# A hybrid decoder step on one core: the filler runs of the RWKV part's TensorE program are cut to other lengths

## What was changed

Eight calls inside the inverse go from `run(4)` to `run(5)`, and the call behind the mean's head sums from `run(20)` to `run(12)`. Nothing else changes; the sum of steps is the same. The position in `fill` at each call, before and after:

| call | steps given out before | after |
|---|---|---|
| start of the inverse | 18 | 18 |
| end of the inverse | 50 | 58 |
| ahead of the chain, run(4) | 55 to 59 | 63 to 67 |
| end of the chain | 75 | 83 |
| behind `s8_done`, run(10) | 79 to 89 | 87 to 97 |
| behind the mean's sums | 89 to 109 | 97 to 109 |
| end | 128 | 128 |

```diff
                     each(4, of(n_d), of(t_d), inv_mm, crossed=(1, 0))
-                    run(4)
+                    run(5)
...
                     each(2, of(t2), of(inv), inv_mm, crossed=(0, 1), keep=True)
-                    run(4)
+                    run(5)
...
                     each(2, of(t_d), of(inv), inv_mm, crossed=(1, 0), keep=True)
-                    run(4)
+                    run(5)
...
                     each(2, of(x2), of(inv), inv_mm, crossed=(0, 1), keep=True)
-                    run(4)
+                    run(5)
                     for n in range(2):
...
                         each(4, of(inv), lambda c: eye2, inv_mm, crossed=(1, 0))
-                        run(4)
+                        run(5)
...
                         each(2, of(n_d), of(t2), inv_mm, crossed=(0, 1))
-                        run(4)
+                        run(5)
...
                     head_sums(y_t, 4, mean_done)
-                    run(20)
+                    run(12)
                     pe.wait_ge(s8_next.sem, s8_next.at(i, 1))
```

## The computation

```python
h = _rms_norm(x, norm_pre[l])
z = h @ w_in[l]                        # all projections, N_COLS wide
# RWKV-7 branch, 32 heads of 64, per token:
sa = einsum('nhvk,nhk->nhv', S, a_t)
S = S * w_t + sa[..., None] * b_t + v_t[..., None] * k_t
y = einsum('nhvk,nhk->nhv', S, r_t)
# y - mean, / sqrt(var), * lnx_w + lnx_b, + bonus, * silu(za)
# GLA branch, 4 heads, chunks of 64
m = sigmoid(ga) * oa + sigmoid(gb) * ob
x = x + _rms_norm(m @ w_out[l], norm_post[l])
```

## The kernel as it stood

| | us |
|---|---|
| median of three runs (lowest, highest) | 2988.94 (2987.89, 2996.24) |
| profiled execution | 2991.96 |
| its span | 2990.4 |
| TensorE busy in it (share) | 2876.0 (96%) |
| VectorE busy | 1737.1 (58%) |
| ScalarE busy | 1072.0 (36%) |
| mean granted TensorE clock | 0.987 |

### One profiled run, no edit

The page is one execution under the profiler, slowest core; times in us unless marked ns, Lnnn a source line. Parts: engine busy times, 40 slices in busy tenths (PEclk is TensorE's granted clock), DMA queues, the critical chain, the costliest instruction groups (busy, mean ns, idle before and its releaser), DMA issues. The chain is left out here.

```text
span 2990.4 us, 78906 instructions
## 1 busy us (share of the span) xinstructions
PE 2876.0 (96%) x33575; PEld 2701.6 (90%) x33575; DVE 1737.1 (58%) x2594; ACT 1072.0 (36%) x1818; POOL 405.4 (14%) x812
## 2 busy tenths in 40 slices
PE   7999999999997999999999999999999999997997
PEld 6998998998986899899999999999999999996997
DVE  5455544636635576576675675675675665765323
ACT  4332432424322243243243343243343343343332
POOL 5001001001004022021021021021121120121000
PEclk9999999999998999999999999999999999998998
DMA  5224324324323222132132132222222222222522
GB/s 162 77 71 142 108 57 155 109 57 155 108 85 122 60 75 74 45 88 73 46 84 73 51 81 68 58 74 67 67 74 66 67 74 62 71 73 96 161 85 92
DMA packets 368508, 255.29 MB, mean 85 GB/s; under 512 B 19380, under 2 KB 347568, under 8 KB 366256
## 3 DMA queue, kind: packets, MB, share of 16 engines
q1 hardware_dynamic: 342560, 184.18, 22.6%
q0 software_dynamic: 25600, 66.02, 7.0%
HBM read 212.69 MB, written 37.45 MB: 84 GB/s over the span
## 5 line engine op out<-in xcount | busy, mean ns | idle before, releaser
L204 PE MATMUL psum<-act_hi,w_hi 128*128 128x280 f32 (+1 forms) x4672 | 1423.7, 305 | 14.5 <-DVE w_lo L190 8.9
L206 PE MATMUL psum<-act_hi,w_lo 128*128 128x280 f32 (+1 forms) x4672 | 1363.4, 292 | 0.7 <-issue 0.7
L205 PE MATMUL psum<-act_lo,w_hi 128*128 128x280 f32 (+1 forms) x4672 | 1362.3, 292 | 0.3 <-issue 0.3
L204 PEld LDWEIGHTS psum<-act_hi,w_hi 128*128 128x128 f32 (+1 forms) x4672 | 880.7, 189 | 66.8 <-issue 36.4
L205 PEld LDWEIGHTS psum<-act_lo,w_hi 128*128 128x128 f32 (+1 forms) x4672 | 879.9, 188 | 5.1 <-issue 1.6
L206 PEld LDWEIGHTS psum<-act_hi,w_lo 128*128 128x128 f32 (+1 forms) x4672 | 879.6, 188 | 0.0
L190 DVE TENSOR_TENSOR w_lo<-raw,w_hi 128x1024 fp32r<-128x1024 f32 (+1 forms) x324 | 396.2, 1223 | 286.3 <-ACT w_hi L182 276.7
L182 ACT CAST w_hi<-raw 128x1024 fp32r<-128x1024 f32 (+1 forms) x324 | 339.5, 1048 | 32.4 <-DMA raw<-in_w_out_dram 15.0
L1701 POOL DMA_DIRECT2D out_s_rwkv_dram<-arena x128 | 77.5, 613 | 1320.6 <-ACT arena L1853 1160.8
L2173 PE MATMUL psum<-arena 64*64 64x64 f32 x9984 | 206.5, 223 | 21.0 <-issue 14.8
L2173 PEld LDWEIGHTS psum<-arena 64*64 64x64 f32 x9984 | 182.3, 134 | 46.5 <-issue 44.3
(11 more groups left out here) (342 smaller groups left out, 3510.1 us busy)
## 6 DMA issues: line engine op xcount, KB each, us to landing
raw<-in_w_in_dram SPq DMA_DIRECT2D x288, 512.0 KB, 4.3
arena<-in_state_gla_dram POOLq DMA_DIRECT2D x32, 512.0 KB, 5.1
out_s_gla_dram<-arena POOLq DMA_DIRECT2D x32, 512.0 KB, 3.3
raw<-in_w_out_dram SPq DMA_DIRECT2D x32, 512.0 KB, 4.6
ob_dram<-arena POOLq DMA_DIRECT2D x16, 280.0 KB, 3.2
arena<-ob_dram POOLq DMA_DIRECT2D x16, 280.0 KB, 4.8
m_dram<-arena POOLq DMA_DIRECT2D x16, 280.0 KB, 2.6
act_lo<-m_dram SPq DMA_DIRECT2D x1, 4200.0 KB, 16.7
```

The costliest lines, as they stand in the source:

```text
L204: pe.matmul(out, hi, act_hi[:, k, cols], start=(k == 0), stop=False)
L205: pe.matmul(out, hi, act_lo[:, k, cols], start=False, stop=False)
L206: mm = pe.matmul(out, lo, act_hi[:, k, cols], start=False, stop=(k == KT - 1))
```

## Measured

The kernel needs nearly the same time, 0.18% more.

The changed kernel takes 2996.26 us on the median (2991.59 to 2999.42 in 21 runs), the kernel before 2990.38 beside it (2984.86 to 2997.44 in 21 runs). The ratio is 1.0018 [1.0011, 1.0024]: 5.9 us slower, inside the 0.3% that had been named as no change. Forecast was +4, from 2988.94 to 2993. The profiled execution took 2996.3 us, with a span of 2994.8 us.

What follows compares the result with a forecast made beforehand. TensorE, busy 96% of the span, was taken as the bound. 2991.96 - 10.7 + 11.6 + 3.0 = 2995.9 us for the profiled execution, 2993 in the median's terms; range for 8 in 10: 2983 to 3003.

Steps and rivals of the forecast that it cites:

- The copies: ScalarE's and VectorE's copies in the inverse: already hidden, 0.8 us ahead of TensorE, so a fifth step gains 0.
- Part 1: Five steps for four in the inverse: fewer stops for want of instructions, -10.7 us, bounds -21.4 and 0.
- The 246 of the prediction: Instructions per fetched block of TensorE's list, taken as 67,150 products and weight loads over 273 packets.
- the two thirds: Inverse, turn 2: stops shrink by up to one step per run ahead, 2.0 of 3.1 us; 14 of 21.4 us.
- Part 2: Step 97, tenth of run(10): waits for VectorE's low part of tile 7, 0.77 us in 15 turns, +11.6, bounds 8.0 and 15.
- Part 3: Shorter cover behind the mean: run(12) and eight transposes still hide the path to the variance's sums, 0.
- Part 4: Last turn: eight steps move into the inverse, little is won back at the chain, +3.0 us, bounds 2 and 4.5.
- the clock: Last turn: with steps ending earlier, a few more products may run at TensorE's lower 1.2 GHz, 0 to 1.5 us.
- A: The forecast itself: gain in the inverse 6 to 16 us, time 2988 to 2998, chance 0.52.
- B: Instruction blocks are ahead again in the inverse and nearly all stops go: 2982, chance 0.18.
- C: Slower: nothing gained in the inverse, the wait at step 97 decides, 3003.5, chance 0.24.
- D: Stops in the inverse go and no wait comes at step 97: 2977, chance 0.06.

Runs made afterwards that it cites:

- e4: Kernel before with three steps instead of four in each of the inverse's eight runs and twelve instead of four ahead of the chain: 3080.07 us, ratio 1.0289.
- e6: Kernel before with 128 semaphore increments on TensorE's queue ahead of turn 0, nothing else: 3008.56 us, ratio 1.0051.
- e7: Kernel before with three steps instead of four in the inverse's eight runs and fourteen instead of six ahead of the inverse: 2989.78 us, ratio 0.9984.
- e10: Kernel before with ten steps instead of six ahead of the inverse and sixteen instead of twenty behind the mean, except last turn: 2972.80 us, ratio 0.9945.
- e1: Changed kernel with run(10) cut to run(9) and thirteen steps instead of twelve behind the mean's sums: 2988.22 us, ratio 0.9977 to the kernel before.
- e3: e1 with the last turn keeping four steps in each run of the inverse: 2986.20 us, ratio 0.9977 to the kernel before.
- e5: e3 with six steps instead of five in the inverse's first four runs, four in its last four, last turn unchanged: 2981.13 us, ratio 0.9959 to before.
- e9: e3 with ten steps instead of six ahead of the inverse, four in its last four runs, last turn unchanged: 2977.87 us, ratio 0.9957 to before.
- e2: Kernel before with twelve steps instead of four ahead of the chain and twelve instead of twenty behind the mean's sums: 3009.03 us, ratio 1.0050.

## Afterwards

### Why the prediction was right, and where its steps were off

**The copies, 0.** Right. No row of after names L1811 or the copies on VectorE as what TensorE waits for in the inverse; e4, where such a row appears, shows what it would have looked like.

**Part 1, -10.7.** The stops gave back 12.3 us in turns 0 to 14, the sum close to the value taken. What they are was right too: the blocks of 256 fit every kernel, and e6 moved the stops with the list. The 246 of the prediction came out low because it left out 1,683 instructions, mostly semaphore waits and increments: TensorE's list has 68,833, which is 269 blocks of 256 for the 273 packets. That a dense group "eats one block in about the time in which the next arrives" was too kind: 2.26 us against at least 3.3. And the 21.4 us taken for all stops were too many, since those of turns 0 to 14 before sum to 18.4; two thirds of these went. Against the Trainium skill's page "Runtime: NRT & Kernel Launch", section "Instruction fetch mechanics", the runs bear out the block of 256 and contradict that its fetch stays hidden here. But the picture behind the two thirds, that each stop shrinks by the steps ahead of it, did not hold. In turn 2 it gave 0.59, 0.47 and 0 us for what would be left. From start to start the three stops went from 1.20, 1.53 and 1.10 us to 0.46, 1.90 and none. The second grew, inside a run:

```profile
1226.56 0.29 PE L206 MATMUL psum<-act_hi,w_lo 128*128 128x280 f32 x1
1228.46 0.40 PE L204 MATMUL psum<-act_hi,w_hi 128*128 128x280 f32 x1 [1.61 <-issue]
```

And e7 and e10 show that steps ahead of the inverse do the same, so it isn't the place between two groups that counts. The term was right here as a sum whose single parts were not, and the half that was taken as its value was a choice, so its closeness is in part luck.

**Part 2, +11.6.** The wait came where it was named, behind `s8_done`, in all 15 turns, at 0.70 us instead of 0.77: 10.5 us. The step that was off is the way from VectorE's end to TensorE's start. I had taken 0.14 us from another wait; here it is 1954.89 - (1952.35 + 2.49) = 0.05. Its two bounds held. Its other half, that nobody gives the time back, isn't settled: removing the wait (e1) brought 4.7 us in the profiled stretch, where stops came back, and 12 us by the medians.

**Part 3, 0.** Right: no wait for the variance's square appeared.

**Part 4, +3.0.** The last turn became 3.5 us longer, by four terms. Up to the group behind the inverse's last run it is 2.39 us later: the eight steps' 3.1, less 0.7 of its own stops in the inverse (0.35 of them in the one that the table counts, the rest under 0.3 us), which I had left out. From there to the chain 0.45 us come back (0.46 predicted). The links up to the copy behind them take 7.98 us for 6.98, +1.0, where I had -0.1; and the group behind the chain (L2317) takes 1.69 us for 1.09, +0.6. So the term that was under-sized is the clock, 1.7 us where 0.5 had been added and 1.5 was the bound; the stops hid it. The last turn after, start of the chain and links:

```profile
2730.65 0.41 PE L2312 MATMUL psum<-arena 128*128 128x64 f32 x2 [0.55 <-DVE arena L2036]
...
2733.50 0.41 PE L2312 MATMUL psum<-arena 128*128 128x64 f32 x2 [0.54 <-DVE arena L2048]
2734.45 0.65 PE L2312 MATMUL psum<-arena 128*128 128x64 f32 x2 [0.54 <-DVE arena L2048]
2735.63 0.66 PE L2312 MATMUL psum<-arena 128*128 128x64 f32 x2 [0.54 <-DVE arena L2048]
2736.83 0.66 PE L2312 MATMUL psum<-arena 128*128 128x64 f32 x2 [0.54 <-DVE arena L2048]
2738.03 0.66 PE L2312 MATMUL psum<-arena 128*128 128x64 f32 x2 [0.54 <-DVE arena L2048]
```

and stretch by stretch (PE, PEld, DVE, ACT, POOL busy, clock, DMA share, GB/s):

```profile
2731.00:2733.00 2.00, 0.87 (x5) 0.59 (x4) 0.57 (x2) 0.00 (x0) 0.00 (x0) 1.00 0.70 190
2733.00:2736.40 3.40, 1.72 (x6) 1.29 (x6) 1.30 (x4) 0.00 (x0) 0.00 (x0) 0.72 1.13 324
2736.40:2740.00 3.60, 2.63 (x30) 2.38 (x32) 1.70 (x5) 0.00 (x0) 0.00 (x0) 0.50 1.04 397
```

From 2733.50 on the links take 0.95 us (to 2734.45) and 1.18, then 1.20 each. The clock falls to its lower level of 1.2 GHz within the chain, 3.8 us behind its start, where it fell behind it before (2736.3), 7.7 us behind its start. From 2731.00 to 2733.00, ahead of the fall, TensorE was busy 0.87 us of 2.00, in links that now have no steps. So "a link with no step takes 0.95" was true at full clock only. How early the clock falls differs between executions too. In e1, whose last turn is that of the changed kernel, it fell 1.9 us behind the start of the chain; with the last turn's steps in their old places it fell 5.5 to 7.7 us behind it, and so still within the last links in e3 and e7, where one of them takes 1.20 us. That it comes earlier with the steps gone fits all of these; that their absence is the cause is argued. In e3, e5 and e10, which leave the last turn as it was, it takes 111.1 to 111.4 us.

**The sum.** -12.3 + 10.5 + 3.5 is +1.7, the growth of the stretch. The profiled executions differ by 4.3 us, with 1.9 ahead of turn 0 and 0.7 behind the recurrence, of which I can say no more than that they move about as much from kernel to kernel. The medians differ by 5.9. In the prediction's terms the sum was +3.9; the three terms missed it by -1.6, -1.1 and +0.5, and both the 4.3 and the 5.9 hold time outside the recurrence, of which it said nothing.

**The rivals.** A stood. B (all stops go) is refuted for this change by 6.0 us that are left, but e9 comes near it (2.9 us). C is e2. D is refuted by the wait's 15 rows. What would beat both was in none of them: e10.

**What stays open.** What sets the pace of the blocks, and why a few stops are longer than the pattern (1.9 us in turn 2 after, 2.4 in e5). That steps ahead of the inverse help the stops inside it fits the spacing of the packets: with no two starts closer than 3.3 us, time that goes into long instructions ahead of the inverse lets the packets catch up before its dense groups begin. No run varies that spacing, so this stays a reading. The 5.1 us between the medians of e10 and e9 are not clear of noise: their five executions each overlap (2970.99 to 2980.57 and 2971.24 to 2978.22).

### What to carry to other kernels

Idle time of the bounding engine with no releaser, at a fixed distance in its instruction list, was here the list itself arriving too late: count instructions between such stops. A few long instructions ahead of a dense burst of short ones took two thirds of it away (e10), and ahead of the first burst they covered a wait of another engine as well. When filler is moved, go through every place where it has a wait of its own (each tile's first step) and each place where its end gives work to another engine, and ask what now stands in that engine's list ahead of what is needed: one step too early cost 0.70 us a turn here, and one tile's end behind another group 3.1 us a turn. Where the last turn has no filler to spare, leave its order alone (3.5 us here). And put an experiment's median beside its one profile before a few microseconds in a trace are read as an effect.

### What the runs showed of the hardware

- TensorE's stops for want of instructions lie 256 instructions apart or a multiple of it, at the same remainder in every kernel, and nearly all in the dense groups of the inverse. They moved with the list when 128 instructions were put ahead (e6).
- The packets of the instruction queue, 16,384 bytes each, start at least 3.3 us apart in the 16 turns of every kernel here; stops of over 0.45 us end 2.2 to 3.0 us behind the start of one. 123 small products with their weight loads take up 246 instructions in 2.26 us.
- A semaphore increment in TensorE's own list took 0.154 us in a row of 128 (19.6 us from the first to the last), more than a projection product at its pace of 0.13 us. Padding a list with them is no free way to shift it.
- In a chain of small products and VectorE updates a link went from 0.95 to 1.20 us when the granted clock fell from 1.00 to 0.50. The fall came 1.9 to 4.4 us behind the start of the last turn's chain where its filler had gone from between the links (after, e1, e2), and 5.5 to 7.7 us behind it where it had not.
